# Second halves of two weight sums in each group of seven products: from VectorE to GpSimd

### Which function is being tuned?

```python
def swiglu(h, w_gate, w_up, w_down):
    return (jax.nn.silu(h @ w_gate) * (h @ w_up)) @ w_down
...
for l in range(DEPTH):                       # DEPTH = 2
    ...
    x = x + swiglu(rms_norm(x, ffn_norm[l]), w_gate[l], w_up[l], w_down[l])
```

### Which lines change?

The second half (c = 1) of the first two sums is added by GpSimd, in place, ahead of the DMAs that it issues for the group. GpSimd waits for the quarter's load and for the split of the chunk that stood in W11. The semaphores of both sums become one for each half.

```diff
-        first_sum = sem("first_sum")
-        second_sum = sem("second_sum")
+        first_sum = [sem(f"first_sum{c}") for c in range(2)]
+        second_sum = [sem(f"second_sum{c}") for c in range(2)]
...
                     if of == "P5":
-                        sc.wait_ge(first_sum, 2 * g + c + 1)
+                        sc.wait_ge(first_sum[c], g + 1)
                     elif of == "P6":
-                        sc.wait_ge(second_sum, 2 * g + c + 1)
+                        sc.wait_ge(second_sum[c], g + 1)
...
-                if step[2] == "P1":
-                    add_quarter(g, "W12", step[3], first_sum)
-                elif step[2] == "P5":
-                    add_quarter(g, "W22", step[3], second_sum)
+                if step[2:] == ("P1", 0):
+                    add_quarter(g, "W12", 0, first_sum[0])
+                elif step[2:] == ("P5", 0):
+                    add_quarter(g, "W22", 0, second_sum[0])
...
                 for g in range(layer * LAYER_GROUPS, (layer + 1) * LAYER_GROUPS):
+                    for before, w, done in (("P1", "W12", first_sum[1]), ("P5", "W22", second_sum[1])):
+                        gp.wait_ge(landed[quarter_slot(w, 1)], 16 * LOAD_NO["quarter", g, w, 1])
+                        gp.wait_ge(lo_ready, made(GROUP_AT[g, before, 1]))
+                        into, of = raw[:, quarter_slot("W11", 1), :], raw[:, quarter_slot(w, 1), :]
+                        nc.gpsimd.tensor_tensor(into, into, of, ALU.add).then_inc(done, 1)
                     for c in range(2):
-                        gp.wait_ge(second_sum, 2 * g + c + 1)
+                        gp.wait_ge(second_sum[c], g + 1)
                         add_quarter("W12", "W22", c, third_sum[c])
```

### Where does the old version spend its time?

The page is one execution under the profiler, slowest core; times in us unless marked ns, Lnnn a source line. Parts: engine busy times, 40 slices in busy tenths (PEclk is TensorE's granted clock), DMA queues, the critical chain, the costliest instruction groups (busy, mean ns, idle before and its releaser), DMA issues.

```text
span 1751.7 us, 30187 instructions
## 1 busy us (share of the span) xinstructions
PE 1721.8 (98%) x11664; PEld 1583.1 (90%) x11664; DVE 1522.8 (87%) x2085; ACT 1067.3 (61%) x1433; POOL 223.1 (13%) x244
## 2 busy tenths in 40 slices
PE   9999999999999999999999999999999999999998
PEld 6888999899999999889999888899999999999987
DVE  5898989899898999798997779798889998989966
ACT  6656555566666666566775446665656666666654
POOL 2100000001000000364112420000000000010000
PEclk9999999999999999999999999999999999999999
DMA  6677877788888796755445457787787788879772
GB/s 226 215 233 210 254 234 249 234 247 245 247 255 249 239 287 166 244 180 161 149 140 169 156 181 220 226 258 231 249 267 221 232 253 249 241 230 260 231 248 90
DMA packets 111011, 388.67 MB, mean 222 GB/s; under 512 B 12448, under 2 KB 13856, under 8 KB 110752
## 3 DMA queue, kind: packets, MB, share of 16 engines
q1 hardware_dynamic: 94464, 327.03, 52.3%
q0 software_dynamic: 16128, 58.73, 19.6%
q10 hardware_dynamic: 288, 1.11, 0.2%
HBM read 326.01 MB, written 2.10 MB: 187 GB/s over the span
## 4 chain that ended last, share of the span: by engine, by line
PE 82%; DVE 13%; DMA 2%; ACT 2%; issue 1%; SPq 0%; DVEq 0%; ACTq 0%
PE ps L703 31%; PE ps L704 16%; PE ps L898 8%; PE ps L897 8%; PE ps L895 8%; DVE w_lo L1674 5%; DVE raw L1764 3%; PE ps L777 2%; ACT w_hi L1238 1%; PE ps L711 1%; PE ps L712 1%; PE ps L713 1%; DMA raw<-w_stream 1%; DMA raw<-w_group 1%; DVE sums L1785 1%
## 5 line engine op out<-in xcount | busy, mean ns | idle before, releaser
L1238 ACT ACTIVATE w_hi<-raw 128x1024 fp32r<-128x1024 f32 (+2 forms) x794 | 818.6, 1037 | 450.5 <-PE ps L704 328.2
L1674 DVE TENSOR_TENSOR w_lo<-raw,w_hi 128x1024 fp32r<-128x1024 f32 (+2 forms) x793 | 942.1, 1199 | 141.0 <-ACT w_hi L1238 137.6
L703 PE MATMUL ps<-act,w_hi 128*128 128x512 f32 x1376 | 487.0, 392 | 5.3 <-DVE act L1794 3.1
L703 PE MATMUL ps<-xg,w_hi 128*128 128x512 f32 x1088 | 384.5, 393 | 7.7 <-DVE w_lo L1674 7.5
L704 PE MATMUL ps<-act,w_lo 128*128 128x256 f32 x1376 | 387.4, 282 | 0.0
L703 PEld LDWEIGHTS ps<-act,w_hi 128*128 128x128 f32 x1376 | 258.4, 188 | 56.7 <-DVE act L1794 3.7
L704 PE MATMUL ps<-xg,w_lo 128*128 128x256 f32 x1088 | 306.4, 282 | 0.0
L895 PE MATMUL ps<-w_hi,mix_hi_lo 128*128 128x256 f32 x896 | 254.3, 284 | 8.6 <-DVE w_lo L1674 8.3
L704 PEld LDWEIGHTS ps<-act,w_lo 128*128 128x128 f32 x1376 | 259.5, 189 | 0.0
L898 PE MATMUL ps<-w_hi,mix_hi_lo 128*128 128x256 f32 x896 | 252.0, 281 | 0.0
L897 PE MATMUL ps<-w_lo,mix_hi_lo 128*128 128x256 f32 x896 | 251.7, 281 | 0.0
(11 more groups left out here) (246 smaller groups left out, 2164.7 us busy)
## 6 DMA issues: line engine op xcount, KB each, us to landing
raw<-w_stream SPq DMA_DIRECT2D x224, 512.0 KB, 5.1
raw<-w_group SPq DMA_DIRECT2D x224, 512.0 KB, 6.4
raw<-raw POOLq DMA_DIRECT2D x112, 512.0 KB, 5.6
raw<-w_stream SPq DMA_DIRECT2D x64, 384.0 KB, 4.9
raw<-w_o SPq DMA_DIRECT2D x32, 512.0 KB, 3.6
raw<-w_down SPq DMA_DIRECT2D x28, 512.0 KB, 6.3
raw<-w_q_a SPq DMA_DIRECT2D x8, 512.0 KB, 4.4
raw<-w_kv_a SPq DMA_DIRECT2D x8, 512.0 KB, 4.3
```

Of the source, the lines that this page charges most:

```text
L703: pe.matmul(ps[:, bank, :], w_hi[:, s, j * P:(j + 1) * P], moving, start=start, stop=False)
L1238: nc.scalar.activation(dst, src, ACT.Copy).then_inc(hi_ready, 1)
L1674: nc.vector.tensor_tensor(lo, src, hi.bitcast(F32), ALU.subtract).then_inc(lo_ready, 1)
```

### How long did it take before?

| | |
|---|---|
| time, median of 3 | 1754.12 us (1753.44 to 1755.83) |
| profiled execution: time, span | 1753.66 us, 1751.7 us |
| TensorE busy | 1721.8 us (98%) |
| VectorE busy | 1522.8 us (87%) |
| ScalarE busy | 1067.3 us (61%) |
| GpSimd busy | 223.1 us (13%) |
| granted TensorE clock | 0.999 |

### What did the forecast say?

The prediction took the kernel to be bound by TensorE, busy 1721.8 of 1751.7 us. From 1754 us it took 10 for waits saved and added 3 for late sums: 1747 us, range 1738 to 1757.

### Faster or slower?

The kernel now needs 2.2% more time.

| | before | after |
|---|---|---|
| time, median | 1753.78 us (1753.39 to 1755.83) | 1793.51 us (1792.45 to 1795.33) |
| profiled execution: span | 1751.7 us | 1793.5 us |
| TensorE busy | 1721.8 us | 1741.2 us |
| VectorE busy | 1522.8 us | 1554.7 us |
| GpSimd busy | 223.1 us | 384.8 us |

The kernel became slower: ratio 1.0225, 95% interval 1.0212 to 1.0238, or 39.7 us. Work of 68 us was taken off VectorE, and VectorE was busy for 32 us longer.

The account below looks back on a forecast made before the run.

Parts of the forecast that it names:

- The bound and the gain: TensorE, mostly in the two up-projection stages: of 19.1 us of waits for split weight chunks, about 10 would go.
- VectorE's splits beside GpSimd's work keep their 1.2 us.: On VectorE: splitting weight chunks while GpSimd works was claimed to take 1.2 us each, as in the rows seen.
- GpSimd's add, estimated at 4.6 us: On GpSimd: one moved add, estimated as 2.4 x 1.42 / 0.74 = 4.6 us beside a busy VectorE.
- Lateness of the sum, priced at 3 us: At ScalarE: the longer add is mostly hidden; about 3 us come back where the second half's sum is late.
- The way to a slower kernel, 1772 us: ScalarE stalls on GpSimd adds over 5 us; TensorE loses 0.5 us in each of 56: 1772 us; chance of slower 0.15.

### Why was the prediction wrong?

The prediction was 1747 us, 0.4% faster; the kernel took 1793.5 us, 2.25% slower. The main cause: GpSimd's add and VectorE's operations with two SBUF inputs keep each other waiting. In the changed kernel VectorE's splits, adds and two smaller groups became 94 us longer, more than the 68 us that it was rid of. With the adds running on GpSimd and nobody waiting for their results the kernel took 1793.7 us; with the adds left out altogether it took 1741.7 us. The 52 us between these two are the price of the adds merely running.

The steps one by one:

- **The bound and the gain.** TensorE at 98%, with 19 us of waits for split chunks, of which about 10 were to go with the 56 adds. That held: with the adds gone and no price elsewhere these waits fell to 8.8 us, and the kernel was 12.7 us faster.
- **"VectorE's splits beside GpSimd's work keep their 1.2 us."** This step failed. In the changed kernel splits took up to 3.43 us and 1.29 us on average in place of 1.20. The prediction took the quarrel between the engines as one-sided: it saw that GpSimd's small operations took 1.42 us on average where 0.74 was possible, and put it down as GpSimd's loss alone. That is what rows look like in which the split came first and GpSimd waited. The other order stood in the same trace of the kernel before, GpSimd first, then the split:

```profile
944.59 0.61 POOL L2259 TENSOR_TENSOR square<-x 128x256 f32 x1 [26.23 <-DVE x L1889]
```

```profile
944.65 1.63 DVE L1674 TENSOR_TENSOR w_lo<-raw,w_hi 128x1024 fp32r<-128x1024 f32 x1 [0.27 <-ACT w_hi L1238]
```

The split begins 0.06 us after GpSimd's square and takes 1.63 us in place of 1.22; it ends 1.1 us after the square. The longest split of that trace took 1.76 us. There the hold-up was small, since a square is short. An add of 128x1024 lasts 2.4 us, and VectorE, nine tenths busy, nearly always has an operation that falls behind it.

The Trainium skill, "SBUF — State Buffer", section "Who interferes with whom", states it as a rule: a VectorE instruction with two SBUF inputs contends with a GpSimd instruction that reads SBUF, and not with one that only writes. The traces here agree on each part: beside GpSimd's adds, VectorE's additions with an input in PSUM kept their 0.42 us; with fills, which only write, in the adds' place, the splits kept 1226 ns; and an add of VectorE behind GpSimd's add took 3.42 us in place of 1.22.

- **GpSimd's add, estimated at 4.6 us.** It took 2.90 us on average, 2.37 at best and 4.40 at worst. It was over-estimated because the prediction scaled the whole operation by the ratio of small ones; what is added is a wait for VectorE's operation, 0.5 us on average and 2.0 at most.
- **Lateness of the sum, priced at 3 us.** Too small: with fills of a small buffer in the adds' place, which ScalarE waited for, there was a delay of 2.55 us and no hold-up of VectorE, and the kernel was 11 us slower than without the sums, nearly the whole gain. So even without the hold-up, the change would have come out about even (1752.7 against 1754.4 us).
- **The way to a slower kernel, 1772 us.** The prediction saw it in ScalarE stalling on a late sum. The size was too small and the mechanism not the main one: the full 1793.7 us appear in a run where ScalarE waits for no add. Once the hold-up is there, the lateness adds nothing that can be seen (1793.5 us with ScalarE waiting for the adds, 1793.7 without).
- **What was left out: the clock.** Idle time was priced as idle time alone. TensorE's waits for splits rose by 21.7 us, and its busy time by 19.4 us for the same matmuls. Most of the latter is the clock: its mean fell from 0.999 to 0.989, which over 1741 us is some 17 us (an estimate). Behind most of the longer gaps it stood at its lower level: after a wait of 2.43 us a 128x512 product took 0.63 us and not 0.39. This share isn't fixed: with the adds running and nobody waiting for them the mean clock was 0.993 and the busy time only 15.6 us above that of the kernel before, in the same time.

### What carries over to other kernels?

Before moving work from VectorE to GpSimd, look at where its inputs lie: if GpSimd's operation reads SBUF and VectorE's queue is full of operations with two SBUF inputs, VectorE may be stopped rather than relieved, here by 1.7 us (94 / 56) for each add that would have taken it 1.22 us itself. A helper engine that takes longer on average than at its best (here 1.42 us against 0.74) can be a sign of such a quarrel, and the trace must then be read in both orders, for the operation that came first and the one that came second. Leaving the work out altogether, and running it where nobody waits for it, are two cheap runs that give the gain and the price separately.

### What was not expected of the hardware?

The hold-up is complete and not a sharing: a held VectorE add, which takes 1.22 us by itself, ended 1.1 us after GpSimd's. GpSimd's fills in the place of the adds, busy for 2.2 us of each 2.55, left VectorE's splits at 1226 ns. And gaps of TensorE of two to three us can cost a good part of their length again in the clock: in the changed kernel 22.4 us more of idle time came with 19.4 us of longer busy time. Not every such gap did so: behind one of 2.43 us a stretch of 10 us had a mean clock of 0.83, and behind one of 2.77 us the second 128x512 product took 0.40 us already.
